# A key/value compressor whose products take split operands, with the row regrouping on GpSimd

### Which function is being tuned?

```python
def compress(x, pe, w1, b1, w2):          # x: (n, length, 2 groups, 64)
    x = x.reshape(n, n_chunks, 16, g, hd)
    w1c = w1.reshape(2, 16, hd, hd)
    part = jnp.einsum('ncsgd,jsde->jncge', x, w1c)
    hid = b1 + jnp.einsum('jsd,jsde->e', pec, w1c)
    for j in range(2):
        hid = hid + part[j, :, j:j + n_cmp]
    return jnp.einsum('ncge,ef->ncgf', jax.nn.silu(hid), w2)
```

### What was edited?

The weights and the turned rows are each split into a high part in `F32R` (ACT) and the remainder (DVE: f32 value minus high part). Each of the 8 products becomes three matmuls with F32R operands: high x low, low x high, high x high, all added in the same bank. `w1_lo` lies where `w1T` lay. Every turned bank is now read by both engines, ACT then DVE. The turns of item i+1 are spread between the products of item i, one bank's turns after each group of three matmuls, with the second product of item i-1 after the seventh. `x_hi`, `x_lo`, `low` and `hid` have one buffer each, `hsum` is gone, and a pair of chunks is overwritten once its products are done. The copies from `raw` to `byg` go from DVE to POOL, which issues the gather of item i+2 behind the copies of item i.

```diff
@@ -1169,41 +1169,62 @@
 
     NI = 2 + 2 * NSEQ
     NCK = [T // CHK] * 2 + [PAST // CHK] * (2 * NSEQ)
-    NBT = [4] * 2 + [8] * (2 * NSEQ)
-    first = [sum(NBT[:i]) for i in range(NI + 1)]
+    NH = [1] * 2 + [2] * (2 * NSEQ)
+    first = [sum(4 * h for h in NH[:i]) for i in range(NI + 1)]
     with ExitStack() as c:
         sb = lambda n, s, d=F32: c.enter_context(nc.sbuf_tensor(n, s, d))
         sem = stage_semaphores(nc, c, "cmp")
         raw = sb("raw", [P, 2, 2, CHK * KVW])
         byg = sb("byg", [P, 2, 2, G, CHK, HD])
-        xT2 = sb("xT2", [P, 2, 8, 512])
-        low = sb("low", [HD, 2, 512])
-        hsum = sb("hsum", [HD, 2, 512])
-        hid = sb("hid", [HD, 2, G, 256])
+        xhi = sb("x_hi", [P, 8, 512], F32R)
+        xlo = sb("x_lo", [P, 8, 512], F32R)
+        low = sb("low", [HD, 512])
+        hid = sb("hid", [HD, G, 256])
+        w1hi = sb("w1_hi", [P, 2, 8, 2, HD], F32R)
+        w1lo = nc.alloc_sbuf_tensor_at("w1_lo", [P, 2, 8, 2, HD], F32R, offset=e.at_w1)
...
+
+        def regrouping(i, half):
+            return (byg[:, i % 2, half, :, :, :].rearrange("p g s d -> p s g d"),
+                    raw[:, i % 2, half, :].rearrange("p (s g d) -> p s g d", g=G, d=HD))
 
         @block.gpsimd
         def _(pool):
-            for i in range(2, NI):
+            def gather(i):
                 n, kv = (i - 2) // 2, i % 2
                 if i >= 4:
-                    pool.wait_ge(regrouped, i - 3)
+                    pool.wait_ge(regrouped, 2 * (i - 3))
                 for half in range(2):
                     col = 2 * n + half
                     pool.indirect_dma_start(raw[:, i % 2, half, :], None, rows[kv],
                                             bass.IndirectOffsetOnAxis(ap=e.rowidx[:, col:col + 1], axis=0)).then_inc(pages_landed[i % 2], 16)
+
+            gather(2)
+            gather(3)
+            for i in range(2, NI):
+                load_wait(pool, pages_landed[i % 2], 2 * (i // 2))
+                pool.wait_ge(turned, first[i - 1])
+                for half in range(2):
+                    dst, src = regrouping(i, half)
+                    pool.tensor_copy(dst, src).then_inc(regrouped, 1)
+                if i + 2 < NI:
+                    gather(i + 2)
 
         @block.tensor
...
+            def turn(i, b):
                 m = min(NCK[i], P)
-                if i < 2:
+                y, half, sp2 = first[i] + b, b % NH[i], b // NH[i]
+                if b == 0 and i < 2:
                     load_wait(pe, prompt_rows_landed[i], 2)
-                else:
-                    pe.wait_ge(regrouped, i - 1)
-                for b in range(NBT[i]):
-                    y = first[i] + b
-                    if y >= 4:
-                        pe.wait_ge((even_kept, odd_kept)[y % 2], y // 2 - 1)
-                    half, sp2 = b // 4, b % 4
-                    for a in range(2):
-                        for g in range(G):
-                            s = 2 * (2 * sp2 + a)
-                            o = (a * G + g) * m
-                            mm = pe.transpose(bank[y % 4][:, o:o + m], byg[0:m, i % 2, half, g, s:s + 2, :].rearrange("p s d -> p (s d)"),
-                                              e.ident[0:m, 0:m])
-                    mm.then_inc(turned, 1)
-
+                elif b == 0:
+                    pe.wait_ge(regrouped, 2 * (i - 1))
+                if y >= 4:
+                    pe.wait_ge(lo_kept, y - 3)
+                for a in range(2):
+                    for g in range(G):
+                        s = 2 * (2 * sp2 + a)
+                        o = (a * G + g) * m
+                        mm = pe.transpose(bank[y % 4][:, o:o + m], byg[0:m, i % 2, half, g, s:s + 2, :].rearrange("p s d -> p (s d)"), e.ident[0:m, 0:m])
+                mm.then_inc(turned, 1)
+
+            for b in range(4):
+                turn(0, b)
             pe.wait_ge(hidden_cleared, 1)
-            turn(0)
+            pe.wait_ge(w1_split, 1)
             for i in range(NI):
                 C, kv = NCK[i], i % 2
-                if i + 1 < NI:
-                    turn(i + 1)
-                if i >= 1:
-                    second(i - 1)
-                pe.wait_ge(even_kept, first[i + 1] // 2)
-                pe.wait_ge(odd_kept, first[i + 1] // 2)
+                out = bank[4 + i % 2][:, 0:G * C]
                 if i >= 2:
                     pe.wait_ge(sums_done, i - 1)
                 for sp in range(8):
-                    mm = pe.matmul(bank[4 + i % 2][:, 0:G * C], e.w1T[:, kv, sp, :, :].rearrange("p j e -> p (j e)"),
-                                   xT2[:, i % 2, sp, 0:G * C], start=(sp == 0), stop=(sp == 7))
-                mm.then_inc(parts_done, 1)
+                    if sp % 2 == 0:
+                        pe.wait_ge(lo_kept, first[i] + (sp // 2 + 1) * NH[i])
+                    hi, lo = (w[:, kv, sp, :, :].rearrange("p j e -> p (j e)") for w in (w1hi, w1lo))
+                    x = slice(0, G * C)
+                    pe.matmul(out, hi, xlo[:, sp, x], start=(sp == 0), stop=False)
+                    pe.matmul(out, lo, xhi[:, sp, x], start=False, stop=False)
+                    mm = pe.matmul(out, hi, xhi[:, sp, x], start=False, stop=(sp == 7))
+                    if sp % 2 == 1:
+                        mm.then_inc(pairs_done, 1)
+                    if i + 1 < NI and NH[i + 1] == 1 and sp % 2 == 1:
+                        turn(i + 1, sp // 2)
+                    if i + 1 < NI and NH[i + 1] == 2 and sp >= 1:
+                        turn(i + 1, sp - 1)
+                        if sp == 7:
+                            turn(i + 1, sp)
+                    if sp == 6 and i >= 1:
+                        second(i - 1)
             second(NI - 1)
 
-        def move(i, b):
-
-            m, half, sp2 = min(NCK[i], P), b // 4, b % 4
+        def move(i, b, dst):
+
+            m, half, sp2 = min(NCK[i], P), b % NH[i], b // NH[i]
             src = bank[(first[i] + b) % 4][:, 0:4 * m].rearrange("p (a g c) -> p a g c", a=2, g=G)
-            dst = xT2[:, i % 2, 2 * sp2:2 * sp2 + 2, 0:G * NCK[i]].rearrange("p a (g c) -> p a g c", g=G)[:, :, :, half * P:half * P + m]
-            return src, dst
-
-        def hidden(act, i):
-            C = NCK[i]
-            act.wait_ge(sums_done, i + 1)
-            if i >= 2:
-                act.wait_ge(outputs_done, i - 1)
-            act.activation(hid[:, i % 2, :, 0:C - 1], hsum[:, i % 2, 0:G * C].rearrange("p (g c) -> p g c", g=G)[:, :, 0:C - 1],
-                           ACT.Silu, bias=e.cbias[:, i % 2:i % 2 + 1]).then_inc(hidden_done, 1)
+            to = dst[:, 2 * sp2:2 * sp2 + 2, 0:G * NCK[i]].rearrange("p a (g c) -> p a g c", g=G)[:, :, :, half * P:half * P + m]
+            return src, to
 
         @block.scalar
         def _(act):
-            def even(i):
-                for b in range(NBT[i]):
-                    if (first[i] + b) % 2 == 0:
-                        act.wait_ge(turned, first[i] + b + 1)
+            def keep_hi(i, b):
+                act.wait_ge(turned, first[i] + b + 1)
+                if i >= 1 and b % NH[i] == 0:
+                    act.wait_ge(pairs_done, 4 * (i - 1) + b // NH[i] + 1)
+                src, to = move(i, b, xhi)
+                act.activation(to, src, ACT.Copy).then_inc(hi_kept, 1)
+
+            def keep_low(i):
+                C = NCK[i]
+                act.wait_ge(pairs_done, 4 * (i + 1))
+                if i >= 1:
+                    act.wait_ge(sums_done, i)
+                act.activation(low[:, 0:G * C], bank[4 + i % 2][HD:P, 0:G * C], ACT.Copy).then_inc(low_kept, 1)
+
+            def hidden(i):
+                C = NCK[i]
+                act.wait_ge(sums_done, i + 1)
+                act.activation(hid[:, :, 0:C - 1], hid[:, :, 0:C - 1], ACT.Silu, bias=e.cbias[:, i % 2:i % 2 + 1]).then_inc(hidden_done, 1)
+
+            act.activation(w1hi[:, :, :, :, :], e.w1T[:, :, :, :, :], ACT.Copy).then_inc(w1_hi_set, 1)
+            for b in range(4):
+                keep_hi(0, b)
+            for i in range(1, NI + 1):
+                if i >= 2:
+                    keep_low(i - 2)
+                n = 4 * NH[i] if i < NI else 0
+                for b in range(n):
+                    keep_hi(i, b)
+                    if b == n // 2 - 1:
                         if i >= 2:
-                            act.wait_ge(parts_done, i - 1)
-                        src, dst = move(i, b)
-                        act.activation(dst, src, ACT.Copy).then_inc(even_kept, 1)
-
-            even(0)
-            for i in range(NI):
-                C = NCK[i]
-                if i + 1 < NI:
-                    even(i + 1)
-                if i >= 1:
-                    hidden(act, i - 1)
-                act.wait_ge(parts_done, i + 1)
-                if i >= 2:
-                    act.wait_ge(sums_done, i - 1)
-                act.activation(low[:, i % 2, 0:G * C], bank[4 + i % 2][HD:P, 0:G * C], ACT.Copy).then_inc(low_kept, 1)
```

(68 more changed lines are left out.)

### What did one profiled run look like?

The page is one execution under the profiler, slowest core; times in us unless marked ns, Lnnn a source line. Parts: engine busy times, 40 slices in busy tenths (PEclk is TensorE's granted clock), DMA queues, the critical chain, the costliest instruction groups (busy, mean ns, idle before and its releaser), DMA issues. The chain is left out here.

```text
span 2357.6 us, 32848 instructions
## 1 busy us (share of the span) xinstructions
PE 2138.2 (91%) x13512; PEld 1804.5 (77%) x13512; DVE 867.1 (37%) x1680; ACT 713.3 (30%) x1485; POOL 534.0 (23%) x506
## 2 busy tenths in 40 slices
PE   7693959987998999987789999999999999999998
PEld 4453635545554667764589999999999999999997
DVE  1657010104442577745541113345313313412424
ACT  2421300002222577754342223233203302302313
POOL 0280000011111566541222222121221222122220
PEclk7887879998999799998989999999999999999999
DMA  8101152306441232227741111311111111111121
GB/s 331 16 1 39 77 116 42 117 17 216 179 169 34 81 82 77 62 76 282 304 135 46 46 45 36 119 37 45 45 46 45 46 47 43 45 53 39 46 62 74
DMA packets 212869, 201.48 MB, mean 85 GB/s; under 512 B 37327, under 2 KB 194999, under 8 KB 204065
## 3 DMA queue, kind: packets, MB, share of 16 engines
q1 hardware_dynamic: 200926, 131.40, 19.1%
q0 software_dynamic: 9216, 67.11, 7.6%
q10 hardware_dynamic: 2578, 0.88, 0.1%
HBM read 177.62 MB, written 21.58 MB: 84 GB/s over the span
## 5 line engine op out<-in xcount | busy, mean ns | idle before, releaser
L2163 PE MATMUL ps<-tail,tail 128*128 128x356 f32 (+2 forms) x2304 | 756.6, 328 | 9.4 <-POOL tail L2561 9.4
L2165 PE MATMUL ps<-tail,tail 128*128 128x356 f32 (+2 forms) x2304 | 750.7, 326 | 0.0
L2164 PE MATMUL ps<-tail,tail 128*128 128x356 f32 (+2 forms) x2304 | 748.7, 325 | 0.0
L2163 PEld LDWEIGHTS ps<-tail,tail 128*128 128x128 f32 x2304 | 435.6, 189 | 12.1 <-POOL tail L2561 9.6
L2561 POOL TENSOR_TENSOR tail<-tail,tail 128x1024 fp32r<-128x1024 f32 x96 | 232.3, 2420 | 923.2 <-ACT tail L2408 923.2
L2164 PEld LDWEIGHTS ps<-tail,tail 128*128 128x128 f32 x2304 | 435.7, 189 | 2.5
L2165 PEld LDWEIGHTS ps<-tail,tail 128*128 128x128 f32 x2304 | 435.9, 189 | 0.0
L2408 ACT ACTIVATE tail<-tail 128x1024 fp32r<-128x1024 f32 x96 | 101.1, 1053 | 320.5 <-PE ps L2165 314.3
L2592 DVE SCALAR_TENSOR_TENSOR tail<-ps,mod,tail 128x346 f32<-128x346 f32 (+2 forms) x120 | 68.7, 573 | 345.9 <-PE ps L2165 336.4
L1625 POOL TENSOR_SCALAR pr<-pr,row_reciprocals,gT 128x640 f32<-128x640 f32 (+7 forms) x128 | 98.8, 781 | 115.5 <-DVE row_reciprocals L1744 113.9
L1259 PE MATMUL ps<-xT,w1T 128*128 128x512 f32 (+1 forms) x288 | 120.8, 576 | 0.0
(11 more groups left out here) (468 smaller groups left out, 2673.0 us busy)
## 6 DMA issues: line engine op xcount, KB each, us to landing
tail<-in_w_ff SPq DMA_DIRECT2D x64, 512.0 KB, 3.9
wada_late<-in_w_ada SPq DMA_DIRECT2D x32, 512.0 KB, 4.0
wada<-in_w_ada SPq DMA_DIRECT2D x4, 2048.0 KB, 11.9
tail<-in_w_in SPq DMA_DIRECT2D x16, 512.0 KB, 3.7
x_keep<-xT SPq DMA_DIRECT2D x1, 4224.0 KB, 11.5
h_keep<-hT SPq DMA_DIRECT2D x1, 4224.0 KB, 13.5
tail<-x_keep SPq DMA_DIRECT2D x1, 4224.0 KB, 13.3
xrow<-in_x_prompt SPq DMA_DIRECT2D x8, 512.0 KB, 7.4
```

Of the source, the lines that this page charges most:

```text
L2163: pe.matmul(out, whi[:, kw, :], xlo(kx), start=(i == 0), stop=False)
L2164: pe.matmul(out, wlo[:, kw, :], xhi(kx), start=False, stop=False)
L2165: mm = pe.matmul(out, whi[:, kw, :], xhi(kx), start=False, stop=(i == n - 1))
```

### How long did it take before?

| what | value |
|---|---|
| time, median of 3 (lowest to highest) | 2365.39 us (2356.02 to 2365.83) |
| profiled execution, time and span | 2359.43 us, span 2357.6 us |
| busy over the whole span: PE, DVE, ACT, POOL | 91%, 37%, 30%, 23% |
| mean granted TensorE clock, as a share of full speed | 0.936 |
| stretch 560 to 760 us, in the compressor: PE busy | 181.87 us of 200 |
| the same stretch: DVE, ACT, POOL busy | 87.83, 56.57, 24.67 us |
| the same stretch: granted clock, DMA busy share | 0.99, 0.37 |
| first turns of the compressor, end of its last DVE operation | 535.8 us, 757.0 us |

### What was predicted before the run?

PE was taken to bound the compressor: items falling from 12.13 to about 10.4 us save 27 us over sixteen, the stage's ends perhaps 5 us, about 32 us together, giving 2332 us, range 2315 to 2347 us.

### Faster or slower?

The kernel now needs 1.3% less time.

The changed kernel takes 2330.47 us (median of 4 runs, 2324.41 to 2336.39) against 2360.70 us (4 runs, 2355.26 to 2365.83): a ratio of 0.9872, 95% interval 0.9833 to 0.9911. That is 30 us less, where 2332 us was forecast. The profiled execution took 2331.06 us, its span is 2329.3 us.

The account below looks back on a forecast made before the run.

Parts of the forecast that it names:

- The products: Compressor, per cached item: 24 F32R matmuls of 512 columns, 0.22 to 0.235 us each, cut products from 7.13 to about 5.4 us.
- Turns, second product and gaps: Compressor, per cached item: 3.69 us of turns and 1.3 us of second product and gaps stay; mixing kinds adds 0.3 us.
- The item before: Compressor before the change: twelve items between products at 600.43 and 746.04 us, so 12.13 us each.
- The ends: Ends of the compressor stage: products start while last banks are being split and block waits go, perhaps 5 us more saved.
- The sum: Whole saving: sixteen items at 1.7 us give 27 us, the stage's ends perhaps 5 us, about 32 us together.
- The other engines stay under an item's time: Compressor, under 10.4 us an item: DVE 6.8 us, POOL about 7.5 us, ACT's operations no longer, DMA with room.
- the strongest way to the other side: POOL copies at its subtraction's pace, 12.3 us with issues; with contention 13 us an item, kernel 2375 us; slower given 0.03.
- Later stages pass the gain on: Stages behind the compressor should pass its gain on, since the tail is a solid PE chain; no loss was sized.

### Why was the prediction right, and which of its steps missed?

**The main cause.** The kernel is 30 us faster (2360.70 to 2330.47 us, ratio 0.9872 [0.9833, 0.9911]) because PE bounds the compressor and its work for one of the 16 cached items fell from 12.32 to 10.05 us. Of those 2.27 us, 1.33 are the price of the operands: with the three F32R matmuls put back to one f32 matmul, and all else as changed, an item took 11.38 us and the stage 18.4 us more. The other 0.94 us are the order (turns between the products, the second product behind seven groups of them), and 0.85 us is the length of a wait of PE for ACT's Silu that this order took away.

**The products (forecast: 7.13 us become 5.4 us).** Right within 0.2 us. A 512-column F32R matmul takes about 0.23 us and three take 0.70 us, so eight products take 5.6 us; an f32 one takes 0.86 us, eight 6.9 us. The forecast scaled the pace of such matmuls in the tail (0.162 us for some 354 columns) and gave 0.22 to 0.235 us. The Trainium skill, page "FP8 and Floating Point Precision", section "TensorE Precision Notes", says that true FP32 makes four passes through the array, high and low parts each with each. The traces agree: 0.86 us is 3.7 times 0.23 us, and the change makes three of the four products by hand and leaves out low x low.

**Turns, second product and gaps (forecast: 3.69 and 1.3 us stay, plus 0.3 us for mixing).** Mis-sized, on two counts that both fell on the good side. Before, PE stood idle 0.85 us in front of each second product, for ACT's Silu; the change puts seven groups of products in front of it and the wait is gone. And mixing F32R products with f32 turns cost nothing that the timeline shows: a group of three products and four turns returns every 1.14 us, eight of them make 9.1 us, and the second product takes the rest of 10.05 us. The forecast's sum is wrong besides: its terms, 5.4 + 3.69 + 1.3 + 0.3 us, add up to 10.7 us, and the 10.4 us that it used leaves the 0.3 us out. With it, sixteen items would have saved 23 us and the whole forecast would have been 28 us. An item took 10.05 us.

**The item before (forecast: 12.13 us).** It was 12.32 us. The twelve items of the sum reached to the last item's products, which have no turns of a next item in front of them (3.69 us less, and a wait for Silu of 2.15 us in place of 0.85 us). So the item before was put too low and the changed one too high, and the saving per item was 2.27 us and not 1.7 us.

**The ends (forecast: 5 us more, because an item's products start while its last banks are still being split, and the block waits go).** This step failed; the ends brought nothing. The compressor opens with two prompt items, whose products have 128 columns only. From the landing of their second rows to the end of the first cached item's products it is 26.2 us before and 26.4 us after, with 0.8 us of turns still to do. Two things differ there, and no run separates them fully. At 128 columns splitting costs time: with one f32 matmul for three in the same order, two such products with their turns took 1.77 us and not 2.09 us, both at the lower clock level, and this stretch, the next item's turns counted, was 1.4 us shorter (25.6 against 27.0 us). And the clock stayed at its lower level longer: after 9.3 us idle PE ran without a gap at a granted 0.50 until some 558.5 us, 13.8 us from the landing, where before it had 0.50 until 549 us and again from 556 to 559 us. The order plays into it: with split products and the turns in a block the clock rose about 10 us after the landing, and the stretch was 3.7 us shorter (23.3 against 27.0 us). Behind the last product both kernels take the same 4.6 us to the stage's end.

**The sum.** 27 + 5 = 32 us were forecast for the stage, and 34.4 us came, nearly all of it as 15 items of 2.27 us; of these the kernel kept 30 us. That the forecast lies 2 us from this is in part luck: the item's saving was put too low, the ends 5 us too high, and the loss behind the compressor at nothing, and these errors offset each other.

**The other engines stay under an item's time (forecast).** Right. In 100 us of the stage DVE was busy for 63 us, ACT 58 and POOL 53, while PE was full. POOL's copy of 2048 columns takes 1.89 us on the mean, under the 2.4 us given as a bound; the strongest way to the other side, by which POOL would copy at the pace of its subtraction (2.42 us for 1024 columns) and set an item's time, did not come. But the move to POOL was not needed: with both copies on DVE, placed early in an item, an item took 10.05 us as well. With one of them placed behind the item's last low part it took 11.59 us, because PE waited 1.31 us for it. Moved to POOL in the kernel before, alone, the copies changed nothing (12.33 us an item).

**Later stages pass the gain on (forecast).** Nearly. The stage ended 34.3 us earlier in the trace and the span was 28.3 us shorter. The largest part of the rest is in the decode stretch, which took 134.1 us before and 139.1 us and 138.4 us in two traces of the changed kernel, with a DMA share of 0.6 to 0.9 in stretches of 50 us. Its length moves between 134.1 and 139.4 us among eight traces with the same decode code, and what moves it was not settled; the kernel before has one trace only.

### What carries over to other kernels?

Splitting f32 operands into F32R parts paid here when the moving side was wide (512 columns at the higher clock level: 0.70 us for three against 0.86 us) and cost time when it was narrow (128 columns: 2.09 against 1.77 us for two products with their turns at the lower level, 0.75 against 0.66 us for one with its turns at the higher). No width between was measured. It doubles the eviction work, since both engines must read every bank, so it belongs together with an order in which the evictions of the next item run beside the products of this one; here the turns in one block cost 0.8 us an item, though they made the opening with its narrow products 3.7 us shorter. When PE waits for some work of another engine, look at where it stands in that engine's order before moving it: the same copies on the same engine cost 1.5 us an item or nothing.

### What was not expected of the hardware?

POOL's copies did not slow DVE's low parts, which read one operand from PSUM and one from SBUF. A low part of 512 columns took 690 ns on the mean where POOL made the copies beside it and 687 ns where POOL made none; POOL's copies of 2048 f32 columns took 1.89 us on the mean, DVE's own 1.22 us. Alternating F32R products and f32 turns on PE at every group left no gap of its own (1.14 us a group, of which 0.70 us are three products and 0.44 us four turns). In the compressor's opening the clock rose 5 us after the landing in the kernel before, 7.5 us after it with POOL's copies in that kernel, and between 9 and 14 us after it in the traces of the changed kernel and its variants; why was not settled. The landing of the prompt's rows ahead of the compressor moved between 540.5 and 550.9 us over eight traces, with the same code in the stages in front of the compressor: a spread of 10 us, a third of the whole gain.
